# A decoder layer on eight cores: prompt tokens dealt out in alternate runs of 256, page slots begun at the own values, and smaller changes in attention, convolution and MLP

## The edit

- Token order: a core owns four runs of 256 tokens (6, 4, 2, 0 or 7, 5, 3, 1 of its sequence), and the other tokens are the run ahead of each. All masks by core go away; attention needs 160 tiles instead of 224.
- A weight of the attention is the difference of two neighbouring running products, so the second sigmoid of each tile and the product with it are gone. The scores have one PSUM bank instead of two.
- Other tokens' keys and values and the samples' queries come first; then own values, own keys, queries. Slots are placed from the own values on: 10, 12 and 8 there, 51 in attention, 9 in memory attention, 57 in 14 groups of the merge. The rings have 3 pairs. The memory queries' projection and half of the queries' fill the attention stage.
- Scores on K pages take one matmul of 256 columns instead of two of 128.
- The convolution's input is made two column groups at a time, between the norms, with exp and ln instead of sigmoid; the x tiles are loaded ahead of the weights.
- Projection weights and `wm` are loaded in quarters, a quarter or two after each pair of pages, `wm` two turns later than its buffer comes free in the order of slots.
- MLP: the up projection takes 1088 tokens as 364, 364, 360 instead of 512, 512, 64. The down projection of the 64 sample tokens is split into two halves of 256 columns, on two halves of the output's partitions. y is stored in quarters.

```diff
--- before.py
+++ after.py
+RUN = 256
+NRUN = 4
...
-RING = 4
+RING = 3
...
-M_TAIL = 13
+M_TAIL = 14
...
+        N_ATT = 160
+        NSTEP = N_ATT + 6
+        M_ITS = [it for it in range(9 * M_TAIL) if it % 9 // 3 < 2]
+        STAGES = [("OV", 16, 10), ("OK", 16, 12), ("Q0", 8, 8), ("AT", NSTEP, 51), ("PM", 11, 9), ("MG", len(M_ITS), 0)]
+        SLOTS, first_slot = {}, 0
+        for name_, items_, count_ in STAGES:
+            if name_ == "MG":
+                count_ = NSLOT - first_slot
+            for i_ in range(items_):
+                SLOTS[name_, M_ITS[i_] if name_ == "MG" else i_] = range(first_slot + count_ * i_ // items_, first_slot + count_ * (i_ + 1) // items_)
+            first_slot += count_
+        slots_of = lambda stage, i: SLOTS.get((stage, i), ())
...
-        CG = [(hT, 0, 512), (hT, 512, 512), (hT, 1024, 64), (hTp, 0, 30)]
-        C_NEED = (4, 8, 9, 10)
+        C_NEED = (4, 8, 9, 16)
+        C_W = (512, 512, 64, 120)
...
+        FSEQ = [("t", i) for i in range(8)] + [("c", 0, 0), ("c", 1, 0), ("t", 8), ("c", 0, 1), ("c", 1, 1), ("t", 9), ("c", 0, 2), ("c", 1, 2),
+                ("t", 10), ("t", 11), ("c", 0, 3), ("c", 1, 3), ("t", 12), ("t", 13), ("c", 2, 0), ("c", 2, 1), ("t", 14), ("c", 2, 2), ("c", 2, 3),
+                ("t", 15), ("t", 16), ("t", 17), ("c", 3, 0), ("c", 3, 1), ("t", 18), ("c", 3, 2), ("c", 3, 3)]
+        CUNITS = [it[1:] for it in FSEQ if it[0] == "c"]
...
+        def act_conv_e(n):
+            w = C_W[CUNITS[n][0]]
             act.wait_ge(s_cv, n + 1)
             if n >= 2:
                 act.wait_ge(s_cvM, n - 1)
-            act.activation(out=ctmp[n % 2][:, 0:w], in_=ps[5 + 2 * (n % 2)][:, 0:w], func=AF.Sigmoid).then_inc(s_cvA, 1)
+            act.activation(out=ctmp[n % 2][:, 0:w], in_=ps[5 + 2 * (n % 2)][:, 0:w], func=AF.Exp, scale=-1.0).then_inc(s_cvE, 1)
+
+        def dve_conv_c(n):
+            c_ = ctmp[n % 2][:, 0:C_W[CUNITS[n][0]]]
+            dve.wait_ge(s_cvE, n + 1)
+            dve.tensor_scalar(out=c_, in0=c_, scalar1=1e15, scalar2=None, op0=ALU.min).then_inc(s_cvC, 1)
+
+        def act_conv_l(n):
+            c_ = ctmp[n % 2][:, 0:C_W[CUNITS[n][0]]]
+            act.wait_ge(s_cvC, n + 1)
+            act.activation(out=c_, in_=c_, func=AF.Ln, bias=1.0).then_inc(s_cvL, 1)
+            act.wait_ge(s_cvL, n + 1)
+            act.activation(out=c_, in_=c_, func=AF.Exp, scale=-1.0).then_inc(s_cvA, 1)
...
+        OSEQ = [("h", n) for n in range(0, N_K1B + 3)] + [("m", 0), ("m", 1)] + [("h", n) for n in range(N_K1B + 3, N_Q0S)] + [("v", v) for v in range(0, 4)] + [("h", N_Q0S)] + \
+            [("v", v) for v in range(4, 9)] + [("v", v) for v in range(9, 13)] + [("h", N_Q1S)] + [("v", v) for v in range(13, 17)] + [("h", N_QMS), ("v", 17)]
+        TAPS_AT, taps_ = [], 0
...
             for h in range(NH):
-                for i in range(2):
-                    k = pe.matmul(SB_[32 * s:32 * s + 32, i * 128:(i + 1) * 128], lhsT=Qz[:, b, h, :], rhs=Kst[(2 * (NMP + j) + i) % (2 * RING)][:, h * 128:(h + 1) * 128],
-                                  start=(h == 0 and i == 0), stop=(h == NH - 1), skip_group_check=True)
+                k = pe.matmul(SB_[32 * s:32 * s + 32, 0:WC].rearrange("p (i c) -> p i c", i=2), lhsT=Qz[:, g % 2, s, 32 * h:32 * h + 32],
+                              rhs=KR[(NMP + j) % RING][:, :, h * 128:(h + 1) * 128], start=(h == 0), stop=(h == NH - 1), skip_group_check=True)
...
+        def pe_own():
+            for i in range(16):
+                pe_value(18 + i)
+                for k in slots_of("OV", i):
+                    pe_slot(k)
+            for n, (stage, i) in enumerate(OWN, N_KO):
+                pe_head_raw(n)
+                if n > N_KO:
+                    pe_head_sum(n - 1)
+                for k in slots_of(stage, i):
+                    pe_slot(k)
+            pe_head_sum(N_Q1 - 1)
...
+        def pe_att_Z(t):
+            a = tiles[t]
+            c, hh, wo_ = a.h // 4, a.h % 4, 256 - a.off
+            if t >= 1:
+                pe.wait_ge(s_sg, t)
+            if t == 0:
+                pe.wait_ge(s_kc, 16)
+                pe.wait_ge(s_qc, 8)
+            if t == 80:
+                pe.wait_ge(s_qc, 16)
+            q_ = qT[:, a.h, a.ib * 128:(a.ib + 1) * 128]
+            pe.matmul(ZB_[:, 0:wo_], lhsT=q_, rhs=KT["o", c][:, hh, RUN * a.r + a.off:RUN * a.r + RUN], start=True, stop=False, skip_group_check=True)
+            if a.first:
+                pe.matmul(ZB_[:, 0:128], lhsT=identb, rhs=mdiag, start=False, stop=False, skip_group_check=True)
+            pe.matmul(ZB_[:, wo_:a.w], lhsT=q_, rhs=KT["x", c][:, hh, RUN * a.r:RUN * a.r + RUN], start=False, stop=True, skip_group_check=True).then_inc(s_z, 1)
...
+        def pe_fill(s):
+            f = s - F0
+            if 0 <= f < 8 * FU and f % FU < 8:
+                pe_head_raw(N_Q1 + f // FU, 2 * (f % FU), 2 * (f % FU) + 2)
+            if f % FU == 0 and FU <= f <= 8 * FU:
+                pe_head_sum(N_Q1 + f // FU - 1)
...
-                z_ = ZB_[t % 2][:, 0:w]
-                if c0 < TP:
-                    act.activation(out=Bf[t % 2][:, 0:w], in_=z_, func=AF.Sigmoid, scale=SCALE, bias=bsb[:, h:h + 1]).then_inc(s_sg, 1)
-                    act.activation(out=Kf[t % 2][:, 1:w + 1], in_=z_, func=AF.Sigmoid, scale=-SCALE, bias=sm[:, 18 + h:19 + h]).then_inc(s_sg, 1)
-                else:
-                    act.activation(out=Bf[t % 2][:, 0:w], in_=z_, func=AF.Sigmoid, scale=sm[:, 0:1], bias=sm[:, 2 + h:3 + h]).then_inc(s_sg, 1)
-                    act.activation(out=Kf[t % 2][:, 1:w + 1], in_=z_, func=AF.Sigmoid, scale=sm[:, 1:2], bias=sm[:, 10 + h:11 + h]).then_inc(s_sg, 1)
-
...
-                dve.tensor_tensor_scan(out=Xf[t % 2][:, 0:w + 1], data0=Kf[t % 2][:, 0:w + 1], data1=ones_w(w + 1), initial=c_,
-                                       op0=ALU.mult, op1=ALU.mult).then_inc(s_sc, 1)
...
-                dve.tensor_tensor(out=Af[t % 2][:, 0:w], in0=Bf[t % 2][:, 0:w], in1=Xf[t % 2][:, 0:w], op=ALU.mult).then_inc(s_a, 1)
...
+                    if t == 80:
+                        act.wait_ge(s_rqn, 2)
+                    act.wait_ge(s_z, t + 1)
+                    if t >= 2:
+                        act.wait_ge(s_sc, t - 1)
+                    act.activation(out=Kf[t % 2][:, 1:w + 1], in_=ZB_[:, 0:w], func=AF.Sigmoid, scale=rqn[:, 8 * h + ib:8 * h + ib + 1],
+                                   bias=sm[:, 18 + h:19 + h]).then_inc(s_sg, 1)
...
+                    c_ = 1.0 if tiles[t].first else Xf[(t - 1) % 2][:, tiles[t - 1].w:tiles[t - 1].w + 1]
+                    dve.tensor_tensor_scan(out=Xf[t % 2][:, 0:w + 1], data0=Kf[t % 2][:, 0:w + 1], data1=ones_w(w + 1), initial=c_,
+                                           op0=ALU.mult, op1=ALU.mult).then_inc(s_sc, 1)
+                    dve.wait_ge(s_sc, t + 1)
+                    if t >= 2:
+                        dve.wait_ge(s_T, t - 1)
+                    dve.tensor_tensor(out=Af[t % 2][:, 0:w], in0=Xf[t % 2][:, 0:w], in1=Xf[t % 2][:, 1:w + 1], op=ALU.subtract).then_inc(s_a, 1)
...
+        THIRDS = [(0, 364), (364, 364), (728, 360)]
...
+        def pe_down(d, wt):
+            bank = ps[4 + d % 4]
+            if d % 9 < 8:
+                pe_tm(bank, 128, wt, 8, ffq, d % 9 * 128, s_dn)
+                return
+            for k in range(8):
+                for hf in range(2):
+                    i = pe.matmul(bank[64 * hf:64 * hf + 64, 0:256], lhsT=ffq[:, k, TP:NT], rhs=wt[:, k, 256 * hf:256 * hf + 256], start=(k == 0), stop=(k == 7))
...
+        J_K0O, J_K1O, J_Q0, J_Q1 = before("OV", 7), before("OV", 15), before("OK", 7), before("Q0", 7)
+        J_QM, J_WM0, J_WM1 = before("AT", F0 + 7 * FU + 7), before("PM", 0), before("PM", 7) + 2
+        J_WM = {m: before("MG", 9 * (m - 1)) + 2 for m in range(2, M_TAIL + 1)}
+        pieces = lambda J, J0, per: range(per * (J - J0), min(4, per * (J - J0 + 1))) if J >= J0 else ()
...
+            for q in pieces(J, J_WM0, 1):
+                if q == 0:
+                    pool.wait_ge(s_oc, 64)
+                pool_wm(0, q)
+            for q in pieces(J, J_WM1, 2):
+                if q == 0:
+                    pool.wait_ge(s_hmm, N_END)
+                pool_wm(1, q)
...
+def own_runs(half):
+    return [6 + half - 2 * r for r in range(NRUN)]
+
+
+def run_rows(x, run):
+    if run < 0:
+        return np.zeros((RUN, x.shape[1]), np.float32)
+    return x[run * RUN:(run + 1) * RUN][::-1]
...
-            "x_prev": np.ascontiguousarray(x_prompt[b, 0:TP][::-1]), "x_own": np.ascontiguousarray(x_prompt[b, half * TP:(half + 1) * TP][::-1]),
+            "x_own": cat([run_rows(x_prompt[b], r) for r in own_runs(half)]), "x_prev": cat([run_rows(x_prompt[b], r - 1) for r in own_runs(half)]),
```

More of the change, by code:

```diff
@@ L2 @@
 from contextlib import ExitStack
+from collections import namedtuple
 import concourse.bass as bass
@@ L484, in dve_taps @@
+        acs = [at(f"acs{i}", R_K + 20480 + 256 * i, [128, TS]) for i in range(2)]
```

(82 more changed lines are left out.)

1763 lines of the change are left out of this document (927 added, 836 removed).

## The program it belongs to

```python
def stick_breaking_block(q, k, v, q_pos, k_pos, b_sb):
    z = jnp.einsum('bqhd,bkhd->bhqk', q, k).astype(jnp.float32) * (HEAD_DIM ** -0.5)
    z = z + b_sb.astype(jnp.float32)[None, :, None, None]
    causal = k_pos[None, :] < q_pos[:, None]
    log_keep = jnp.where(causal, jax.nn.log_sigmoid(-z), 0.0)
    after = lax.cumsum(log_keep, axis=3, reverse=True) - log_keep
    a = jnp.where(causal, jnp.exp(jax.nn.log_sigmoid(z) + after), 0.0)
    return jnp.einsum('bhqk,bkhd->bqhd', a.astype(v.dtype), v)
...
def trunk_layer(x, conv_hist, past_k, past_v, mem_k, mem_v, p):
    h = rms_norm(x, p['g_mix'])
    proj = h @ p['w_in']
    u_lin, u_gate, q_sb, k_sb, v_sb, q_mem, gate_logits = jnp.split(proj, SPLIT_POINTS, axis=-1)
    u = u_lin * jax.nn.sigmoid(u_gate)
    u_ext = jnp.concatenate([conv_hist, u], axis=1)
    c = depthwise_causal_conv(u_ext, p['w_dw'], p['b_dw'])
    c = jax.nn.silu(layer_norm(c, p['g_conv_ln'], p['b_conv_ln']))
    y_conv = c @ p['w_conv_out']
...
    o = stick_breaking_sweep(q, k_all, v_all, past_len, p['b_sb'])
    y_sb = o.reshape(b, t, SB_WIDTH) @ p['w_sb_out']
    y_mem = memory_attend(qm, mem_k, mem_v).reshape(b, t, MEM_WIDTH) @ p['w_mem_out']
...
    merged = gates[:, :, 0] * y_conv + gates[:, :, 1] * y_sb + gates[:, :, 2] * y_mem
    x = x + merged @ p['w_o']
    h2 = rms_norm(x, p['g_mlp'])
    x = x + jnp.square(jax.nn.relu(h2 @ p['w_up'])) @ p['w_down']
    return x, u_ext[:, -CONV_HIST:], k, v
```

## Baseline

| what | value |
|---|---|
| time, median of 3 runs | 3118.73 us (3104.82 to 3138.07) |
| the profiled execution | 3118.73 us, its span 3118.9 us on the slowest core |
| spans of the 8 cores | 3081.7 to 3118.9 us |
| TensorE busy | 2631.3 us, 84% |
| VectorE busy | 1212.4 us, 39% |
| ScalarE busy | 918.7 us, 29% |
| moved by GpSimd's DMA queue | 278.96 MB, 54.9% of 16 engines' time |
| stage borders in the trace (us) | norm 0, keys 181, values 341, queries 485, memory attention 690, attention 790, merge 1285, last merge groups 1870, output projection 1987, MLP 2113, end 3119 |

### One profiled run, no edit

The page is one execution under the profiler, slowest core; times in us unless marked ns, Lnnn a source line. Parts: engine busy times, 40 slices in busy tenths (PEclk is TensorE's granted clock), DMA queues, the critical chain, the costliest instruction groups (busy, mean ns, idle before and its releaser), DMA issues.

```text
span 3118.9 us, 49398 instructions; the slowest of 8 cores (3081.7 to 3118.9 us)
## 1 busy us (share of the span) xinstructions
PE 2631.3 (84%) x18255; PEld 1393.4 (45%) x18566; DVE 1212.4 (39%) x1743; ACT 918.7 (29%) x1733; POOL 615.7 (20%) x631
## 2 busy tenths in 40 slices
PE   1889898866776767878778889999999999999998
PEld 1444443424555555444444444444444444444443
DVE  2468741128777777111111122333322322323323
ACT  2854312448777777111111111112001010010010
POOL 0000000003556666544444420000000000000000
PEclk9989999965667666999999999999999999999999
DMA  9452424205989889999999989532433524424423
GB/s 197 154 111 64 97 77 86 41 1 92 140 130 138 134 131 152 166 166 165 166 164 168 164 135 172 161 68 41 82 64 59 95 45 78 81 41 82 77 46 128
DMA packets 109225, 339.79 MB, mean 109 GB/s; under 512 B 14464, under 2 KB 16000, under 8 KB 93440
## 3 DMA queue, kind: packets, MB, share of 16 engines
q0 software_dynamic: 92080, 278.96, 54.9%
q1 hardware_dynamic: 16912, 57.65, 5.3%
HBM read 593.20 MB, written 22.28 MB: 197 GB/s over the span
## 4 chain that ended last, share of the span: by engine, by line
PE 65%; DMA 11%; issue 7%; ACT 7%; DVE 7%; another core or an unknown queue 1%; POOL 1%; DVEq 0%; ACTq 0%; SPq 0%; POOLq 0%
PE pb L121 24%; PE pb L115 21%; DMA Vst<-poolv,idx 8%; PE pb L1256 6%; DVE Xf L927 4%; PE pb L1094 3%; PE pb L1254 2%; PE pb L269 2%; PE pb L401 1%; DMA xt<-x_own 1%; PE pb L877 1%; DMA wm<-w_m 1%; DVE Af L932 1%; ACT Bf L914 1%
## 5 line engine op out<-in xcount | busy, mean ns | idle before, releaser
L121 PE MATMUL pb<-wo,ffq 128*128 128x512 bf16 (+1 forms) x2256 | 501.5, 379 | 16.1 <-DVE ffq L1583 12.8
L115 PE MATMUL pb<-mrg,wo 128*128 128x512 bf16 (+1 forms) x3016 | 472.0, 317 | 5.6 <-DVE ffq L1583 2.7
L1256 PE MATMUL pb<-hT,wm 128*128 128x512 bf16 (+1 forms) x2295 | 388.7, 322 | 12.7 <-issue 8.2
L121 PEld LDWEIGHTS pb<-wo,ffq 128*128 128x128 bf16 (+1 forms) x2304 | 223.4, 99 | 291.4 <-issue 36.9
L1018 POOL DMA_INDIRECT Kst<-poolk,ptb x256 | 265.3, 1036 | 400.9 <-PE pb L1094 334.1
L115 PEld LDWEIGHTS pb<-mrg,wo 128*128 128x128 bf16 x3072 | 231.2, 98 | 248.1 <-issue 7.7
L1569 ACT ACTIVATE sqf<-pb 128x512 f32<-128x512 f32 (+1 forms) x192 | 84.2, 471 | 837.7 <-PE pb L115 836.5
L1592 DVE TENSOR_TENSOR x<-pb,x 128x512 f32<-128x512 f32 (+1 forms) x288 | 199.0, 691 | 315.8 <-PE pb L121 315.8
L1031 POOL DMA_INDIRECT Vst<-poolv,idx x256 | 286.5, 1119 | 127.7 <-issue 73.4
L1256 PEld LDWEIGHTS pb<-hT,wm 128*128 128x128 bf16 x2304 | 179.9, 100 | 204.0 <-issue 31.3
L1281 DVE TENSOR_TENSOR sg<-pb,sg 128x512 f32<-128x512 f32 x96 | 66.4, 692 | 512.9 <-ACT sg L1272 423.1
(11 more groups left out here) (196 smaller groups left out, 2860.6 us busy)
## 6 DMA issues: line engine op xcount, KB each, us to landing
wm<-w_m POOLq DMA_DIRECT2D x16, 2048.0 KB
wo<-w_up POOLq DMA_DIRECT2D x16, 2048.0 KB, 14.3
wo<-w_dn POOLq DMA_DIRECT2D x32, 1024.0 KB, 7.9
w<-w_f POOLq DMA_DIRECT2D x7, 2048.0 KB, 17.4
xt<-x_own SPq DMA_DIRECT2D x8, 1024.0 KB, 14.2
xt<-x_prev SPq DMA_DIRECT2D x8, 1024.0 KB, 4.8
wo<-w_o POOLq DMA_DIRECT2D x4, 2048.0 KB, 24.0
x<-x_own SPq DMA_DIRECT2D x8, 1024.0 KB, 29.6
```

The source lines that it names most:

```text
L115: i = pe.matmul(bank[:, 0:n], lhsT=wt[:, k, mcol * 128:(mcol + 1) * 128], rhs=src[:, k, tok0:tok0 + n], start=(k == 0), stop=(k == KD - 1))
L121: i = pe.matmul(bank[0:r, :], lhsT=src[:, k, tok0:tok0 + r], rhs=wt[:, k, :], start=(k == 0), stop=(k == kc - 1))
L1256: i = pe.matmul(bg[:, 0:n], lhsT=w[:, kb + kc + k, :], rhs=hT[:, k, t0:t0 + n], start=(k == 0), stop=(k == KD - 1))
```

## Measured

Change in run time: -8.2%.

The changed kernel takes 2886 us (median of 7 runs, fastest 2858), the kernel before 3132 us (7 runs, fastest 3105): the ratio is 0.918, 95% interval 0.911 to 0.925. In some executions of either kernel four of the cores run at a lower granted clock and take longer; the medians hold such executions, the ratio leaves them out. The profiled execution took 2861.7 us, its span is 2860.7 us on core 7 (2776.0 to 2809.9 us on cores 0 to 3, 2829.4 to 2860.7 us on cores 4 to 7).

What follows compares the result with a forecast made beforehand. DMA was taken to bind the merge, with DMA, VectorE and ScalarE busy in attention. Norms and other tokens' keys and values, then 1380 us to the merge's end, make 1740; plus 1070 for output projection and MLP: 2810 us, 2710 to 2930.

Steps and rivals of the forecast that it cites:

- the two halves of the mechanism: Attention does less work (160 tiles instead of 224, one sigmoid less); page traffic moves into DMA's idle time before 790 us.
- the stages up to the own queries: Ahead of attention: norms 170 us, other tokens' keys and values 190 us, own values, keys and queries 290 us.
- The forecast that the merge was held by DMA: Merge with slots: DMA full before the change, share 1.03 at 162 GB/s; 600 us taken for the new merge.
- The attention was forecast at 400 us: Attention: 160 tiles instead of 224, at 2.2 us each before; wider tiles and filled-in projections take some back; 95 us less.
- the border used: Start of the attention stage in the kernel before, taken as 790 us, giving 495 us for 224 tiles.
- VectorE becomes the limit: Attention: ScalarE loses one sigmoid of 0.79 us a tile, VectorE keeps its scan of 1.29 us and then limits.
- The MLP was forecast 62 us shorter with the output projection: Output projection and MLP: 1132 us become 1070, by evenly split columns, side-by-side halves and y stores in quarters.
- even thirds: MLP: 64-column matmuls (39.8 us) nearly vanish into 1088 evenly split columns, about 32 us less.
- The other MLP term: MLP: halves of the samples' down projection side by side give up to half of 61.2 us, if they overlap.
- Norm and other tokens' keys and values: Ahead of the own values: norms take 170 us and the other tokens' keys and values 190 us.
- own values, keys and queries: First stages with page traffic, after the other tokens' keys and values: 290 us of the 1380 us to the merge's end.
- The feared way out: Slots: TensorE waits about 3 us for a page in each of 147, early stages stall on weights; 3150 us; slower 0.03.

## Looking back

### Why the prediction was right, and where its terms were off

The forecast was 2810 us (2710 to 2930), by less attention work and by page traffic moved into stages where DMA had been idle; 2886 us was measured, 2862 in the profiled run. Direction, range and the two halves of the mechanism held; the gain was some 17% smaller than forecast, 257 us between the profiled runs instead of 309. That 2861 came as near to 2810 is in part luck: on the slowest core the stages up to the own queries took 81 us less than forecast (569 instead of 650), and memory attention, attention, merge and MLP 132 us more (6, 52, 33 and 41). The 52 and 33 us of attention and merge are those of cores 4 to 7; cores 0 to 3 took 2776 to 2810 us.

**The main cause** is the two changes acting together: less engine work in the attention, and page traffic spread so that the shorter attention isn't held by it. In the kernel before, the attention was held by its engines: with half of the page reads left out it took 539 us instead of 537 on core 5, and some 16 us of 551 less on cores 0 to 3. With 160 tiles and one sigmoid, and the slots where they were, it took 474 us with DMA at 0.96, and the whole kernel gained 90 us. With half of the page reads left out as well the attention took 387 us, and the kernel gained 225 us, where the two cuts alone are worth 90 and 71 (attention times of core 5). So with all slots in attention and merge, some 64 us of the work saved would have gone to traffic (225 - 161; 48 us by the medians of cores 0 to 3, 75 us by those of cores 4 to 7). On cores 0 to 3 the way is seen: with 160 tiles and the slots where they were TensorE waited 60 to 79 us of the attention for pages. The change moves 39 of 147 slots, the first traffic among them, ahead of or behind the attention into stages whose length stayed about the same (517 us before, 512 after, though half of the queries' projection has left them): keys, values and queries, which ran at a DMA share of 0.2 to 0.4, now run at up to 1.04. It leaves 51 slots in the attention, which took 452 us with half of the queries' projections and the convolution's layer norm drawn in, and 57 in the merge instead of 75, which took 633 us instead of 722. Traffic still holds cores 4 to 7 a little, and cores 0 to 3 hardly: with half of the page reads left out of the changed kernel it gained 61 us, and the median of cores 0 to 3 19 us, with 5 us in the attention. No run put the slots back among the attention tiles of the changed kernel, so what the move is worth in that stage is taken from the runs on the kernel before, and how the 257 us divide over the parts of the change was not measured.

**That the place of a slot matters, and not only its work,** was shown by putting 17 slots back: the merge grew by 53 us, the stages that the slots left shrank by 23 us, and the kernel took 29 us more (core 7; on cores 0 to 3 the merge grew by 77 us in the mean and the span by 35). In the merge DMA went back from 0.92 to 1.02. At 3.1 us a slot the 18 slots fewer would be worth 56 us of the 89 by which the merge of the slowest core got shorter, and at 4.5 us 81 us of the 112 of cores 0 to 3: estimates from this run. The scores' one matmul of 256 columns for a pair of K pages in place of two of 128 is a small part of it: on core 1 these matmuls took 71.3 us for 65 pairs before and 48.9 us for 47 after, 1.10 and 1.04 us a pair.

**The forecast that the merge was held by DMA** was right only in part. Halving the page reads in the kernel before made its merge 51 us shorter on core 5, of 707 us; the rest of the merge is TensorE's own work and its order (busy 610 us of it). The forecast allowed 600 us for the new merge; 633 were measured on the slowest core, 595 to 608 on cores 0 to 3.

**The attention was forecast at 400 us, by 2.2 us a tile before.** That figure was wrong: it divided 495 us by 224 tiles, but the attention of the kernel before had begun some 90 us earlier than the border used, and took 2.4 to 2.5 us a tile. After, it is 2.8 us a tile on the slowest core (452 / 160), with the projections in between, and 2.5 us on cores 0 to 3, where the attention took 400 to 407 us. That they hit the forecast is luck: 160 tiles at 2.2 us are 352 us, and 48 us were added for wider tiles and projections; the same working at 2.4 to 2.46 us a tile gives 432 to 442 us. Half of the page reads less takes 33 us off the stage on core 5 and 5 us on cores 0 to 3, so its traffic is not free on cores 4 to 7. That VectorE becomes the limit was not shown: it was busy for 318 of 403 us on core 1, and TensorE's waits there were split over three results, 36.9 us for VectorE's and 31.9 and 27.6 us for two of ScalarE's.

**The MLP was forecast 62 us shorter with the output projection; it became 35 us shorter (1146 to 1111).** The step that failed is the one on even thirds in place of 512, 512 and 64 columns, forecast at 32 us. It took the 64-column matmuls for a cost that nearly vanishes. But their columns only move to the other matmuls: it is 1088 columns in three matmuls either way. With 512, 512, 64 put back in the changed kernel the 3072 matmuls took 475.3 us, with thirds 473.6 us. By the Trainium skill, "TensorE: Matmul & The Clock Gate", section "Wait — 56ns, not 53.3ns?", matmuls issued back to back start as far apart as their columns take at 2.4 GHz, and about 2.5 ns more for each matmul. Three matmuls of 1088 columns in all then take 460.8 ns and 1024 such sets 472 us, an estimate from that page, and this trace agrees (473.6 us).

**The other MLP term held in kind and size.** The halves of the samples' down projection, forecast to save up to half of 61.2 us, brought it to 34.1 us, 27 us less. With the halves one after the other it is 48.9 us: 15 us come from the overlap, 12 us from the narrower form. The Trainium skill, "TensorE: Matmul & The Clock Gate", section "Part 3: Packing small matmuls — row/col tiling", has small matmuls whose outputs lie on different groups of partitions run at the same time. The trace agrees where they are issued in turns: 16 matmuls take 1.06 us in turns and 1.53 us in sequence.

**Norm and other tokens' keys and values** were forecast at 360 us and took 326 us, and own values, keys and queries 243 us instead of 290. The x tiles ahead of the weights may act there, and the table loads of ScalarE: 25 of them alternated between sigmoid and ln in the first 181 us, and after there is none but the first. Which of the two did it was not tried. Groups of ScalarE in that stretch, before and then after:

```profile
L277 ACT ACT_TABLE_LOAD x13 | 16.7, 1283 | 9.3 <-PE pb L269 9.2
L206 ACT ACT_TABLE_LOAD x12 | 15.4, 1283 | 0.9
```

```profile
L223 ACT ACT_TABLE_LOAD x1 | 1.3, 1283 | 11.4 <-DMA xt<-x_own 11.4
```

**The feared way out, rings of 3 pairs and weight quarters between the pages that leave TensorE waiting 3 us in each of 147 slots and end at 3150 us, did not come** (3 us in 147 slots would be 441 us, more than the 340 us from 2810 to 3150): in the merge on core 5 TensorE had waited 43.5 us for pages before (28.7 and 14.8 us, for K and V), and after no wait for a page is among its seven longest. In the own values, keys and queries on core 7 its waits for pages and memory caches come to 3.7 us, and none of its nine longest waits is for a weight. These are TensorE's waits of the kernel before, then after, core 5, merge:

```profile
PE pb L1094 <- DMA Kst<-poolk,ptb: 28.7, 7, 6.8
...
PE pb L1123 <- DMA Vst<-poolv,idx: 14.8, 11, 2.5
```

```profile
PE pb L896 <- ACT Ku L933: 13.0, 10, 1.3
PE pb L896 <- ACT ATu L939: 11.0, 9, 1.2
```

### What to carry to other kernels

When a transfer stream runs beside the compute, price a cut in compute together with the stream: cut the compute alone, halve the stream alone, then do both. If both together gain more than their sum, the stream will hold the shortened stage, and the gain needs the stream moved into stages where DMA is idle. Look at several cores: here some wait for the pages in plain sight and others show only longer waits between engines.
A split of a matmul into even parts saves nothing while the columns and the number of matmuls stay the same; a small output split over two groups of partitions does, if the two halves are issued in turns.
Take stage borders from the first and last instruction of a stage in the trace, not from round numbers.

### What the runs showed of the hardware

- In the attention the granted clock (a mean between the levels of 1.2 and 2.4 GHz) was higher where the stage had less work, and higher still where the shortened stage also had less traffic: on core 5 it was 0.68 in the kernel before and 0.66 with half of the reads, 0.70 with 160 tiles, 0.79 with both cuts, 0.80 in the changed kernel; on core 1 0.68, 0.69, 0.74, 0.79 and 0.87. TensorE's transposes there took 265 ns in the mean with 160 tiles and 247 ns with both cuts (core 5, 700 to 1070 us). On that core the attention got 87 us shorter by the halved reads, and TensorE's busy time in it 28 us (309.8 to 282.1); how much of this is the clock was not separated.
- What reached SBUF with DMA full differed by stage: 149 GB/s at a share of 0.96 in the attention with 160 tiles on core 5 and 158 GB/s at 1.02 on core 1, 164 GB/s at 1.02 in the merge, 183 GB/s at 1.04 in the changed kernel's own values, keys and queries.
- The same traffic showed in two ways. With 160 tiles in the kernel before, cores 0 to 3 took 442 to 445 us for the attention and waited 60 to 79 us of it for pages; cores 4 to 7 took 455 to 474 us, waited 8 us at most for pages, and 38 to 52 us without a releaser that the profile shows.
- In the changed kernel cores 4 to 7 took 2829 to 2861 us and cores 0 to 3 2776 to 2810 us; with half of the page reads all took 2768 to 2800 us. In the kernel before it was the other way round (3082 to 3099 and 3104 to 3119 us). Why the cores differ stays open.
